# Two blocks on one core: whole-row expert pieces, a feature-major small projection, and key choice with all index scores first

## The edit

Three parts, in three phases.

1. `experts`: a piece of weights is now 2 chunks of 128 rows by all 1024 columns where an expert is 1024 wide (`FH == 2`), so a row of it is 4 KB; the size of a piece, 1 MB, and the number of pieces stay. TensorE goes through both column halves for each chunk. SiLU and the product with the up half of both column halves come after all the gate and all the up pieces. In the second block's experts (`FH == 1`) nothing changes.
2. `project_rnn`: the 72 columns are stationary and 512 tokens stream, in two groups of 24 matmuls in place of eight; the result is stored feature-major, as `kw` [72, 1024].
3. `pick_and_project`: the index keys are loaded as they are needed, with no transposes of keys; the eight index weights are transposed. The latents' sums, root and norm move into the run of scores (after pairs 7, 9, 12), and the root becomes exp(-0.5 ln). All 32 key and value products follow after pair 48.

```diff
 def experts(...)
-    KU = 4
-    UP = 2 * FH * (KD // KU)
-    DN = (D // BANK) * (KF // KU)
+    WU = FH * BANK
+    KU = 4 // FH
+    UP = 2 * (KD // KU)
+    DN = D // WU * (KF // KU)
...
-                    for f in range(FH):
-                        fc = slice(f * BANK, (f + 1) * BANK)
-                        for src in (wg_v, wu_v):
-                            for q in range(0, KD, KU):
-                                fill(at, u, src[one, :, q:q + KU, fc])
+                    for src in (wg_v, wu_v):
+                        for q in range(0, KD, KU):
+                            fill(at, u, src[one, :, q:q + KU, :])
...
-                        pe.matmul(out, l_top, w_top[s][:, cs], start=(kk == 0), stop=False)
-                        pe.matmul(out, l_top, w_rest[s][:, cs], start=False, stop=False)
-                        last = pe.matmul(out, l_rest, w_top[s][:, cs], start=False, stop=(kk == n_k - 1))
+                        for f, out in enumerate(outs):
+                            cs = slice(q * WU + f * BANK, q * WU + (f + 1) * BANK)
+                            pe.matmul(out, l_top, w_top[s][:, cs], start=(kk == 0), stop=False)
+                            pe.matmul(out, l_top, w_rest[s][:, cs], start=False, stop=False)
+                            last = pe.matmul(out, l_rest, w_top[s][:, cs], start=False, stop=(kk == n_k - 1))
...
-                            if (u - u0) % 4 == 1:
-                                silu(b, (u - u0) // 4, used_by(at, u))
+                            if u - u0 == UP // 2 - 1:
+                                for f in range(FH):
+                                    silu(b, f, used_by(at, u))
...
-                            if (u - u0) % 4 == 3:
-                                product(b, (u - u0) // 4, used_by(at, u))
+                            if u - u0 == UP - 1:
+                                for f in range(FH):
+                                    product(b, f, used_by(at, u))
...
 def project_rnn(...)
-    steps = [("turn", t) for t in range(n // 2)] + [("small", t) for t in range(n // 2)]
+    steps = [("turn", t) for t in range(n // 2)] + [("small", 0)]
...
-    steps += [("small", t) for t in range(n // 2, n)]
+    steps += [("small", 1)]
...
-                            left = h_top[:, kk, tile_cols(s[1])], h_rest[:, kk, tile_cols(s[1])]
-                            right = s_top[:, kk, :], s_rest[:, kk, :]
+                            cols = slice(s[1] * HALF, (s[1] + 1) * HALF)
+                            left = s_top[:, kk, :], s_rest[:, kk, :]
+                            right = h_top[:, kk, cols], h_rest[:, kk, cols]
...
 def pick_and_project(...)
-                sp.dma_start(kwt[:, :, :], kw.rearrange("(t p) c -> p t c", p=P)).then_inc(small_in, 16)
+                for half in range(2):
+                    sp.dma_start(ki[half * IDX_D:(half + 1) * IDX_D, :], kw[0:IDX_D, :]).then_inc(ki_in, 16)
+                sp.dma_start(wt[:, :], kw[IDX_D:IDX_D + IDX_H, :]).then_inc(ki_in, 16)
...
                 for n in range(N):
                     index_scores(n)
-                    if n >= N - KV:
-                        latent_product(n - (N - KV))
+                    if n == 7:
+                        latent_sums()
+                for g in range(KV):
+                    latent_product(g)
                 for g in range(KV, LAST):
                     product(g)
...
-                act.activation(sel_of(NT2 - 1), acc[:, 0:2, :].rearrange("p b c -> p (b c)"), ACT.Sqrt, bias=eps[:, 0:1],
-                               scale=1.0 / KV_RANK).then_inc(root_done, 1)
+                def log_root():
+                    root = sel_of(NT2 - 1)
+                    act.wait_ge(sums_ready, 1)
+                    act.activation(root, acc[:, 0:2, :].rearrange("p b c -> p (b c)"), ACT.Ln, bias=eps[:, 0:1], scale=1.0 / KV_RANK).then_inc(log_done, 1)
+                    act.wait_ge(log_done, 1)
+                    act.activation(root, root, ACT.Exp, scale=-0.5).then_inc(root_done, 1)
...
-                    if n % 2 == 1 and n // 2 < 3 * R:
-                        top(n // 2)
-                    if n == 15:
+                    if n == 9:
+                        log_root()
+                    if n in (14, 16, 18, 20, 22, 24):
+                        top((n - 14) // 2)
+                    if n == 26:
                         top_w(0)
-                    if n >= N - KV + 1:
-                        take(n - (N - KV) - 1)
-                        store_latent(n - (N - KV) - 1)
-                    if n in (20, 26, 32, 38):
-                        top(3 * R + (n - 20) // 6)
-                take(KV - 1)
-                store_latent(KV - 1)
+                    if n in (28, 32, 36, 40):
+                        top(3 * R + (n - 28) // 4)
+                for g in range(KV):
+                    take(g)
+                    store_latent(g)
...
-                root = sel_of(NT2 - 1)
-                dve.wait_ge(root_done, 1)
-                dve.reciprocal(root, root)
-                dve.drain()
-                for r in range(R):
-                    last = dve.scalar_tensor_tensor(raw[:, r, :], raw[:, r, :], gkv[:, r:r + 1], root, ALU.mult, ALU.mult)
-                dve.drain().then_inc(c_normed, 1)
...
+                    if n == 12:
+                        norm_latents()
```

More of the change, by code:

```diff
@@ L1259, in experts @@
     assert (2 * PER) % R == 0 and (2 * PER) % Q == 0
-    UNIT = KU * BANK
+    UNIT = KU * WU
     wg_v = w_gate.rearrange("e (k p) f -> e p k f", p=P)
@@ L1275, in experts @@
         xt_rest = ph.sb("xt_rest", [P, KD, P], F32R)
-        sg = ph.sb("sg", [P, BANK])
+        sg = ph.sb("sg", [P, FH, BANK])
         hid = ph.sb("hid", [P, FF])
@@ L1348, in fill @@
                     sp.sem_inc(ph.passed, 1)
-                    sp.dma_start(raw[slot(at, u, R)][:, :].rearrange("p (k f) -> p k f", f=BANK),
+                    sp.dma_start(raw[slot(at, u, R)][:, :].rearrange("p (k f) -> p k f", f=WU),
                                  src.rearrange("a p k f -> p (a k) f")).then_inc(landed(at, u)[0], 16)
@@ L1354, in fill_up @@
                     u = u0
-                    for f in range(FH):
-                        fc = slice(f * BANK, (f + 1) * BANK)
-                        for src in (wg_v, wu_v):
-                            for q in range(0, KD, KU):
-                                fill(at, u, src[one, :, q:q + KU, fc])
-                                u += 1
+                    for src in (wg_v, wu_v):
+                        for q in range(0, KD, KU):
+                            fill(at, u, src[one, :, q:q + KU, :])
+                            u += 1
                 def fill_down(at, u0, e):
@@ L1364, in fill_down @@
                     u = u0
-                    for n in range(0, D, BANK):
+                    for n in range(0, D, WU):
                         for q in range(0, KF, KU):
-                            fill(at, u, wd_v[one, :, q:q + KU, n:n + BANK])
+                            fill(at, u, wd_v[one, :, q:q + KU, n:n + WU])
                             u += 1
@@ L1472, in _, with unit @@
                 pe.sem_inc(y_free, 2)
-                def unit(at, u, out, lhs, k0, n_k):
+                def unit(at, u, outs, lhs, k0, n_k):
                     pe.wait_ge(rest_done, number(at, u) + 1 + R)
@@ L1479, in unit @@
                         kk = k0 + q
-                        cs = slice(q * BANK, (q + 1) * BANK)
                         l_top, l_rest = lhs(kk)
-                        pe.matmul(out, l_top, w_top[s][:, cs], start=(kk == 0), stop=False)
-                        pe.matmul(out, l_top, w_rest[s][:, cs], start=False, stop=False)
-                        last = pe.matmul(out, l_rest, w_top[s][:, cs], start=False, stop=(kk == n_k - 1))
+                        for f, out in enumerate(outs):
[3 more added lines that the diff above has]
+                            last = pe.matmul(out, l_rest, w_top[s][:, cs], start=False, stop=(kk == n_k - 1))
                     last.then_inc(w_used, 1)
@@ L1502, in up @@
                     u = u0
[L1503 to L1511, removed]
+                    pe.wait_ge(hid_done, FH * b + FH)
+                    pe.wait_ge(xt_done, 2 * b + 3)
+                    for j in range(2):
+                        for q in range(0, KD, KU):
+                            unit(at, u, [up_ps[f][:, j, :] for f in range(FH)], lambda kk: (xt_top[:, kk, :], xt_rest[:, kk, :]), q, KD)
+                            u += 1
                 def down(b, at, u0, par, after):
@@ L1516, in down @@
                     u = u0
[L1517 to L1520, removed]
+                    pe.wait_ge(y_act, b + 2)
+                    if FH == 2:
+                        pe.wait_ge(y_dve, b + 2)
+                    for half in range(2):
+                        if FH == 1 and half == 1:
+                            pe.wait_ge(y_dve, b + 2)
+                        for i in range(DN // 2):
```

(75 more changed lines are left out.)

3 lines of the change are left out of this document (removed).

## What the kernel has to compute

```python
# block 1: expert-choice FFN, 16 experts, each takes 128 of 1024 tokens; D = FF = 1024
y_e = (silu(x_e @ w_gate[e]) * (x_e @ w_up[e])) @ w_down[e]

# block 2: the last columns of one projection are 64 index-key and 8 index-weight columns
xr, gr, q, ckv, qi, ki, wi, mg = jnp.split(u @ w_in, split_pts, axis=-1)
# key choice, in dsa_attention: 8 index heads of 64, 1024 keys, the best 256 of them per query
rel = relu(einsum('bqhd,bsd->bqhs', qi, k_idx))
score = einsum('bqh,bqhs->bqs', w_idx, rel) * IDX_SCALE
_, sel = top_k(where(causal, score, -inf), 256)
# keys and values come from the latents c_kv = rmsnorm(ckv) (rank 256) by w_uk and w_uv
# beside it: y_a = (gelu(gr) * hr) @ w_rnn_out, gated by sigmoid(merge)
```

## Where the time went without the edit

| what | value |
|---|---|
| median of 3 runs | 4951.02 us |
| profiled execution: own time, span | 4954.11 us, 4952.5 us |
| mean granted TensorE clock | 0.883 |
| PE, DVE, ACT, POOL busy share of the span | 78%, 54%, 38%, 16% |
| DMA | 857.58 MB, mean 173 GB/s |
| first expert phase, about 1800 to 2400 us | 16 experts |
| key choice phase, about 3145 to 3561 us | scores until about 3301 us, then search and choice |

### Its profile

The page is one execution under the profiler, slowest core; times in us unless marked ns, Lnnn a source line. Parts: engine busy times, 40 slices in busy tenths (PEclk is TensorE's granted clock), DMA queues, the critical chain, the costliest instruction groups (busy, mean ns, idle before and its releaser), DMA issues. The chain is left out here.

```text
span 4952.5 us, 54170 instructions
## 1 busy us (share of the span) xinstructions
PE 3868.3 (78%) x19458; PEld 3068.1 (62%) x19458; DVE 2688.3 (54%) x2965; ACT 1892.6 (38%) x2141; POOL 811.0 (16%) x716
## 2 busy tenths in 40 slices
PE   5799989258886829999489999796186784999963
PEld 0588756158885618887377777455055673877752
DVE  0321077644334478888533433359733445988855
ACT  0211045444333227777322232241043123777742
POOL 0000020223321201122300000123043001211102
PEclk7799999679998859999779999898588896999986
DMA  8522150241213249999732221231212455999974
GB/s 365 177 87 73 63 195 10 73 153 48 70 38 130 102 153 348 378 376 378 262 98 90 76 75 67 101 119 66 91 57 77 167 141 191 392 392 392 392 280 185
DMA packets 470289, 857.58 MB, mean 173 GB/s; under 512 B 58128, under 2 KB 167632, under 8 KB 463960
## 3 DMA queue, kind: packets, MB, share of 16 engines
q1 hardware_dynamic: 432648, 738.89, 42.4%
q0 software_dynamic: 28432, 98.37, 5.6%
q10 hardware_dynamic: 9024, 17.83, 1.0%
HBM read 708.58 MB, written 141.70 MB: 172 GB/s over the span
## 5 line engine op out<-in xcount | busy, mean ns | idle before, releaser
L1672 DVE TENSOR_TENSOR exp_w_rest<-exp_raw,exp_w_top 128x2048 fp32r<-128x2048 f32 x384 | 873.0, 2288 | 200.1 <-ACT exp_w_top L1579 194.3
L1579 ACT CAST exp_w_top<-exp_raw 128x2048 fp32r<-128x2048 f32 x384 | 734.8, 1914 | 336.6 <-DMA exp_raw<-in_w_gate 102.0
L1482 PE MATMUL exp_up<-exp_w_top,exp_xt_top 128*128 128x512 f32 x1024 | 407.0, 397 | 4.1 <-issue 2.9
L1484 PE MATMUL exp_up<-exp_w_top,exp_xt_rest 128*128 128x512 f32 x1024 | 404.8, 395 | 0.0
L1483 PE MATMUL exp_up<-exp_w_rest,exp_xt_top 128*128 128x512 f32 x1024 | 404.7, 395 | 0.0
L3359 PE MATMUL proj_acc<-proj_h_top,proj_w_top 128*128 128x512 f32 x800 | 323.5, 404 | 5.8 <-PE proj_acc L3361 5.8
L3361 PE MATMUL proj_acc<-proj_h_top,proj_w_rest 128*128 128x512 f32 x800 | 312.8, 391 | 0.0
L3360 PE MATMUL proj_acc<-proj_h_rest,proj_w_top 128*128 128x512 f32 x800 | 312.7, 391 | 0.0
L1482 PEld LDWEIGHTS exp_up<-exp_w_top,exp_xt_top 128*128 128x128 f32 x1024 | 195.1, 191 | 48.2 <-issue 5.6
L1484 PEld LDWEIGHTS exp_up<-exp_w_top,exp_xt_rest 128*128 128x128 f32 x1024 | 194.7, 190 | 43.7
L1483 PEld LDWEIGHTS exp_up<-exp_w_rest,exp_xt_top 128*128 128x128 f32 x1024 | 194.9, 190 | 42.7
(11 more groups left out here) (551 smaller groups left out, 8925.4 us busy)
## 6 DMA issues: line engine op xcount, KB each, us to landing
exp_raw<-in_moe_w SPq DMA_DIRECT2D x192, 1024.0 KB
exp_raw<-in_w_gate SPq DMA_DIRECT2D x64, 1024.0 KB
exp_raw<-in_w_up SPq DMA_DIRECT2D x64, 1024.0 KB
exp_raw<-in_w_down SPq DMA_DIRECT2D x64, 1024.0 KB
mod_w<-in_w_mod SPq DMA_DIRECT2D x48, 1024.0 KB, 17.9
proj_raw<-in_w_in SPq DMA_DIRECT2D x39, 1024.0 KB, 5.4
exp2x_raw<-in_moe_w SPq DMA_DIRECT2D x18, 1024.0 KB
scratch_rows<-exp_y POOLq DMA_DIRECT2D x32, 512.0 KB, 6.5
```

The lines of the kernel that those rows point to most:

```text
L1482: pe.matmul(out, l_top, w_top[s][:, cs], start=(kk == 0), stop=False)
L1484: last = pe.matmul(out, l_rest, w_top[s][:, cs], start=False, stop=(kk == n_k - 1))
L1579: act.copy(w_top[slot(at, u, Q)][:, :], raw[slot(at, u, R)][:, :]).then_inc(top_done, 1)
L1672: dve.tensor_tensor(w_rest[s][:, :], raw[slot(at, u, R)][:, :], w_top[s][:, :].bitcast(F32), ALU.subtract).then_inc(rest_done, 1)
```

## On the chip

Faster: a run takes 1.6% less time than it did.

The changed kernel took 4875.18 us (median of 4, 4855.74 to 4877.27) against 4945.94 us before (median of 4), ratio 0.9839 with a 95% interval of 0.9811 to 0.9868: about 71 us or 1.6% less. The profiled execution of the changed kernel is the shortest of its four: 4855.74 us, span 4854.2 us, mean granted clock 0.889; the other three had 0.882 to 0.883 and 4873.67 to 4877.27 us. The two traces therefore differ by 98.3 us, more than the medians do.

| phase | before | after | less |
|---|---|---|---|
| first experts | 612.1 | 593.0 | 19.1 |
| small and large projection | 682.7 | 659.8 | 22.9 |
| key choice | 423.9 | 381.0 | 42.9 |
| sparse attention (not changed) | 261.2 | 246.3 | 14.9 |
| all others together | | | -1.5 |

What follows compares the result with a forecast made beforehand. It took VectorE's chain to bound the key choice, TensorE's slow-clock matmul starts the small projection, and DMA the first experts. Savings of 60, 9 and 22 us summed to 91 us, giving 4860 us, range 4835 to 4895.

Steps and rivals of the forecast that it cites:

- Key choice, forecast 60 us: Key choice: VectorE's chain sets the end; its search begins 60 us sooner, with moved products fitting beside search and choice.
- The head: Start of the key choice: adding starts about 15 us sooner because root and reciprocal leave it.
- The moved products: Key choice: about 50 us of products, and those after them, fit beside the 260 us of search and choice.
- the price of a pair standing alone: Key choice, last 32 pairs: 1.3 to 1.9 us of TensorE each, instead of about 3.2 us; about 50 us go.
- the 5 us that the forecast had kept for such things: Key choice: allowance of about 5 us for some ScalarE and VectorE work slipping in.
- Small projection, forecast 9 us: Small projection: 48 matmuls of 512 columns replace 192 of 72 columns, started about every 0.21 us; 9 us go.
- the clock term: Small projection: TensorE's slow clock lasts as long as before; with that, 9 us go.
- Experts, forecast 22 us: First experts: bound by DMA; 4 KB rows at 410 GB/s, 35.5 us per expert towards 33.6; 22 us go over 16.
- TensorE's floor: First experts: TensorE needs about 32.3 us per expert.
- The other side: Experts: SiLU and product hold up TensorE 9 us each, adding 144 us against 69 saved, 5026 us; chance of slower 0.02.

## Looking back

### Why the prediction was right, and what it mis-sized

The forecast was 4860 us with a range of 4835 to 4895 us, as a sum of three terms of 60, 9 and 22 us. The kernel took 4875.18 us, 71 us less than before (ratio 0.9839, interval 0.9811 to 0.9868). Direction and range held. The causes, by phases of the traces: the key choice lost 42.9 us because VectorE's search no longer waits for scores that were held up by products between them; the projection lost 22.9 us because 192 short matmuls, bound by weight loads, became 48 long ones; the experts lost 19.1 us because rows of 4 KB arrive faster than rows of 2 KB. That the sum came close is in part luck: the key choice gave 17 us less than forecast and the small projection 14 us more, and the two errors cancelled. The three phases sum to 85 us in the traces, against 91 forecast and 71 between the medians; two later medians of the kernel before were 4956.87 and 4955.42 us, 80 to 82 us above the changed kernel's.

Rows below that begin with two times are stretches: start:end and length in us; busy us of TensorE, its weight loads, VectorE, ScalarE and GpSimd, with counts; TensorE's granted clock, the DMA share and GB/s. A pair is the scores of one tile of 128 queries and one head; there are 48. A split turns an operand into a rounded top (ScalarE) and a rest (GpSimd or VectorE).

**Key choice, forecast 60 us, measured 43.** The mechanism was right: with the products put back between the pairs the phase took 422.7 us, against 423.9 before and 381.0 changed. The head shortened by 15.9 us, forecast 15. The moved products fitted beside the search: TensorE had its last work near 3375 us and VectorE ended at 3475.5 us. The term that was mis-sized is the price of a pair standing alone. It was taken from TensorE at 2.4 GHz, 1.3 to 1.9 us for a pair, so 50 us saved in the last 32 pairs; they took 65.9 us instead of about 51 and saved 35. Two things were left out, and both had to be lifted for the gain to show in full:

- The clock. The logarithm and exponential in the pairs, each behind a table load of ScalarE of 1.28 us, let TensorE stand idle 4.16 us; its clock had just risen, fell to 0.50 as the idle time began and stayed there until about 3197 us, through 68 us of pairs. The first three rows are the stretches around the fall, the fourth lies in the middle, the last is the recovery.

```profile
3120.00:3125.00 5.00, 5.00 (x10) 1.79 (x8) 1.53 (x3) 0.87 (x2) 0.00 (x0) 0.77 0.18 52
3125.00:3130.00 5.00, 2.77 (x9) 0.89 (x8) 1.24 (x2) 3.76 (x5) 0.00 (x0) 0.91 0.00 0
3130.00:3135.00 5.00, 2.39 (x4) 0.98 (x4) 1.50 (x2) 3.32 (x5) 0.00 (x0) 0.50 0.00 0
...
3150.00:3160.00 10.00, 9.94 (x22) 4.78 (x21) 8.85 (x8) 6.19 (x8) 6.18 (x3) 0.50 0.60 185
...
3195.00:3200.00 5.00, 5.00 (x11) 1.63 (x8) 2.14 (x4) 3.24 (x4) 1.42 (x1) 0.76 0.00 0
```

  The stall alone does not explain how long that lasted. The kernel with the products put back between the pairs had the same idle 4.16 us, ending at 3135.32 us, and was at 1.00 again within 8 us of the first product, which began at 3152.94 us; the kernel before was at 1.00 within 4 us of its first product, at 3197.01 us. So the products had also kept the clock up, and taking them out gave that up. The prediction could have read it: it put the first 16 pairs, which already stood without products, on the 1.2 GHz clock, and the last 32 on 2.4 GHz. Before, with the products put back, and changed:

```profile
3205.00:3255.00 50.00, 50.00 (x165) 28.14 (x164) 20.31 (x20) 24.48 (x37) 7.51 (x4) 1.00 0.39 137
```

```profile
3165.00:3255.00 90.00, 90.00 (x281) 48.07 (x280) 39.68 (x31) 44.24 (x61) 17.60 (x8) 1.00 0.36 126
```

```profile
3135.00:3195.00 60.00, 55.67 (x105) 26.41 (x106) 49.28 (x33) 31.51 (x38) 29.05 (x12) 0.50 0.32 101
```

- VectorE beside GpSimd. The adds of a 768-wide pair took 2.24 us on average instead of 1.02 while GpSimd subtracted rests. Before the change the same stretch existed (1.68 us for the 384-wide adds, against 0.62), but in the three widest tiles VectorE had 14 to 16 us of idle time per tile, and fewer adds were stretched there (1.17 us on average for the 768-wide ones). The page "SBUF — State Buffer" of the Trainium skill, section "SBUF: two separate sides", says that VectorE and GpSimd share a port pair under an exclusive lock, which VectorE takes with an operation in a two-port mode, or with one of two SBUF inputs against a GpSimd operation that reads SBUF. The traces agree as far as they go: these adds have two such inputs and doubled, and one of them lasted 5.73 us beside a subtraction of 5.58 us. One tensor input does not protect: in the search a plain `tensor_scalar` on 6 columns took 0.17 us at the median but up to 4.78 us while GpSimd had work, whereas the counts, a `tensor_scalar` that also writes its accumulator, took 1275 ns at 1024 columns before and after. In which mode these ran no trace shows.

Moving the splits away alone left 62.1 us for these pairs, holding the clock up alone 62.0 us, and both together 44.5 us, below the 51 of the forecast. So the missing 17 us come out as 15 us in these pairs, shown by the runs, 4 us in the search (273.0 against 268.8 us; GpSimd was busy 68.6 us beside it in either kernel, but that 6-column operation took 0.73 us on average instead of 0.62, 32 times) and 4 us in the first 16 pairs (31.0 against 27.1 us), both read from the traces, less the 5 us that the forecast had kept for such things and 1 us more won at the head.

**Small projection, forecast 9 us, measured 23.** The mechanism was right and the clock term mis-sized: the forecast took TensorE's slow clock to last as long as before, so that the new long matmuls, and others behind them, would run at 1.2 GHz. In the trace before, 96 matmuls of 72 columns filled TensorE from 2503.24 us to the next matmul at 2523.73 us with the clock at 0.50 throughout, and 96 more from 2562.06 to 2579.29 us; the second batch began at 1.00 and the clock fell during it although TensorE never stood idle:

```profile
2556.00:2561.00 5.00, 5.00 (x24) 4.14 (x23) 0.00 (x0) 0.59 (x1) 0.00 (x0) 1.00 0.15 56
2561.00:2566.00 5.00, 5.00 (x40) 4.80 (x39) 0.94 (x3) 0.22 (x1) 0.00 (x0) 0.95 0.14 54
2566.00:2571.00 5.00, 5.00 (x26) 5.00 (x25) 0.23 (x1) 0.00 (x0) 0.00 (x0) 0.50 0.05 13
```

It returned to 1.00 some 3 us after 512-column matmuls resumed. After the change the two groups took 8.0 and 5.6 us (from 2489.06 and 2533.36 us), and the clock was at 1.00 from 2494 us on:

```profile
2494.00:2499.00 5.00, 5.00 (x23) 3.40 (x22) 0.00 (x0) 0.58 (x1) 0.00 (x0) 0.97 0.06 17
...
2531.00:2536.00 5.00, 5.00 (x24) 3.52 (x23) 0.00 (x0) 2.35 (x4) 0.00 (x0) 1.00 0.14 52
```

So 37.7 us became 13.6. About 4 us more come from 512-column matmuls that no longer run on a slow clock (before, 7.4 us of them behind the two batches did), and some 5 us go back, since the first group starts 45.6 us into the phase instead of 40.8: it needs the rest of the fourth tile, for which TensorE stood idle 4.41 us. No run isolated this part; that the phase took 658.9 to 660.0 us in all kernels that had it and 680.7 and 682.7 us in the two that had not shows the sum, and the split is read from the trace. The page "TensorE: Matmul & The Clock Gate" of the Trainium skill, section "HAM oscillation — how this bites in real kernels", tells of the clock falling where matmul bursts are parted by waits. The fall at the 4.16 us stall of the key choice agrees with that; the fall inside unbroken 72-column matmuls is not what that section describes.

**Experts, forecast 22 us, measured 19.** The rate of 4 KB rows was estimated at 410 GB/s between the 388 of 2 KB rows and the 426 of 8 KB rows, and undisturbed slices show about 410 (407 to 415). With the rows cut to 2 KB again and all else as changed the phase took 615.8 us, against 612.1 before and 593.0 changed. What was a little off is TensorE's floor: it starts a 512-column matmul every 0.227 us here, so 144 of them and the transposes take about 34.5 us per expert, not the 32.3 assumed. TensorE, busy 400.0 of 400 us, now sets the pace: from one expert to the next it took 34.2 to 34.5 us, where before it took 34.4 to 38.5. The page "DMA: Bandwidth & Descriptors" of the Trainium skill, section "Why small descriptors are slow (HBM only)", gives a fixed overhead of about 3 cycles per packet beside one cycle per 32 bytes. An estimate from it is 2.3% between 2 KB and 4 KB rows; measured are 5.7% (388 to 410 GB/s), so the direction agrees and the measurement decides the size.

**The other side**, SiLU and the product behind all gate and up pieces holding up TensorE by 9 us per expert, did not happen: in 400 us of the phase TensorE had no idle time.

**Sparse attention, forecast 0, 15 us in the trace.** The phase is not touched. In the traces TensorE's clock rose either 17 to 21 us into it (246.3 to 247.9 us long, three of eight kernels) or 54 to 63 us into it (260.1 to 264.8 us, five kernels, the one before among them). It is not a gain to count on: it appears in the shortest of the four executions of the changed kernel, and the other three, 18 to 22 us longer at a mean clock of 0.882 to 0.883, look like the late kind, though no trace of them was taken. What decides between the two was not found. For that reason the kernels here are ranked by their phases, not by their medians: the splits moved behind the pairs made the phase 5 us longer and yet gave a ratio of 0.9807 against 0.9839, with three of its four executions at a mean clock of 0.886 to 0.887, where three of the changed kernel's four were at 0.882 to 0.883.

### What to carry to other kernels

When work is moved out from between the steps of a serial chain, price what is left with the clock and the neighbours it will then have, and look for a stretch of the old trace where it already ran like that: a chain with two limits side by side shows little until both are lifted (4, 4 and together 21 us here). Work that stretches VectorE costs little while VectorE has idle time to hide it, and shows once it has none. The matmuls with 72 moving columns cost their weight loads here (the loads were busy 5.00 of 5 us); making the few columns stationary and streaming the many gave 13.6 us for 37.7.

### What the runs showed of the hardware

- TensorE's granted clock fell from 1.00 to 0.50 within unbroken 72-column matmuls, one started every 0.11 us, then every 0.21 us; in the kernel with only the experts changed it fell within the same batch, 6.2 us after its start instead of 3.4.
- Score pairs kept TensorE busy 8.87 to 10.00 of 10 us from 3140 to 3200 us, but for 7.67 us in one of these stretches, with the clock at 0.50 until about 3197 us. With products between the pairs it was at 1.00. Unused matmuls between them raised it to 0.86, and to 0.96 where the adds were not stretched either.
- Rows of 2, 4 and 8 KB ran at 388, 410 and 426 GB/s with all 16 DMA engines busy.
- A plain `tensor_scalar` on 6 columns took 0.17 us at the median and up to 4.78 us while GpSimd had work; counts that write an accumulator were not stretched (1275 ns at 1024 columns).
- One phase that was not changed took 246 to 248 or 260 to 265 us, by when TensorE's clock rose in it.
